# Output gates beside GLU and mLSTM, and S5 in rounds of three whole fp32 units

**Trace summary.** One profiled execution on the slowest core, in us unless ns is written; L12 is line 12 of the kernel. 1 busy time (PEld: TensorE's weight loads), 2 busy tenths in 40 slices (PEclk: granted clock), 3 DMA queues, 4 the chain that ended last, 5 costly groups with the idle time before them and its releaser, 6 DMA issues.

```text
span 3500.8 us, 50655 instructions
## 1 busy us (share of the span) xinstructions
PE 3351.7 (96%) x20740; PEld 2971.4 (85%) x20740; DVE 2260.2 (65%) x3099; ACT 1575.3 (45%) x2047; POOL 249.0 (7%) x153
## 2 busy tenths in 40 slices
PE   7998979999999988999888999999999999999998
PEld 7997768888888888888778988888888888888887
DVE  4654557654565456799446789877545566666665
ACT  3554436664444444222443444444445444444443
POOL 0000110000000002466000000000000000000001
PEclk9998999999999999999999999999999999999999
DMA  5553125666555554554334566666677777767664
GB/s 178 165 177 111 61 97 184 222 217 205 187 186 187 187 155 142 173 170 162 118 103 144 170 207 204 205 228 229 220 234 250 235 235 236 236 235 233 229 204 145
DMA packets 216432, 653.37 MB, mean 187 GB/s; under 512 B 37446, under 2 KB 56551, under 8 KB 214119
## 3 DMA queue, kind: packets, MB, share of 16 engines
q1 hardware_dynamic: 199736, 629.02, 55.1%
q10 hardware_dynamic: 16464, 21.11, 1.7%
HBM read 605.80 MB, written 44.24 MB: 186 GB/s over the span
## 4 chain that ended last, share of the span: by engine, by line
PE 82%; DVE 11%; ACT 3%; issue 1%; DMA 1%; ACTq 0%; POOL 0%; SPq 0%; POOLq 0%; DVEq 0%
PE psum L499 82%; DVE w_lo L1054 3%; ACT w_hi L1920 1%; ACT mixers L2098 1%; DVE mixers L1540 1%; DVE xs L1540 1%; DVE mixers L1422 1%; DVE xs L1090 1%; DVE x L1076 1%; DVE xs L1422 0%; DVE rstd L1070 0%; DMA raw<-in_w_in 0%; DMA raw<-in_w_v 0%; DVE routing L1782 0%; PE psum L503 0%
## 5 line engine op out<-in xcount | busy, mean ns | idle before, releaser
L499 PE MATMUL psum<-x,w_hi 128*128 128x512 f32 (+1 forms) x7744 | 2149.3, 349 | 74.0 <-DVE x L1076 37.4
L1054 DVE TENSOR_TENSOR w_lo<-raw,w_hi 128x1024 fp32r<-128x1024 f32 x1010 | 1258.6, 1247 | 1015.5 <-ACT w_hi L1920 1013.8
L1920 ACT ACTIVATE w_hi<-raw 128x1024 fp32r<-128x1024 f32 x1010 | 1067.9, 1058 | 1440.0 <-PE psum L499 1324.8
L499 PE MATMUL psum<-x,w_lo 128*128 128x256 f32 (+1 forms) x5920 | 1677.1, 283 | 0.0
L499 PEld LDWEIGHTS psum<-x,w_hi 128*128 128x128 f32 x7744 | 1361.0, 193 | 281.6 <-issue 50.8
L499 PEld LDWEIGHTS psum<-x,w_lo 128*128 128x128 f32 (+1 forms) x5920 | 1136.1, 192 | 0.4
L499 PE MATMUL psum<-expert_hidden,w_hi 128*128 128x512 f32 x1024 | 361.9, 397 | 0.0
L499 PE MATMUL psum<-mlp_hidden,w_hi 128*128 128x512 f32 x1024 | 361.9, 397 | 0.0
L499 PE MATMUL psum<-mlp_hidden,w_lo 128*128 128x256 f32 x1024 | 288.2, 281 | 0.0
L499 PE MATMUL psum<-expert_hidden,w_lo 128*128 128x256 f32 x1024 | 288.2, 281 | 0.0
L499 PEld LDWEIGHTS psum<-mlp_hidden,w_hi 128*128 128x128 f32 x1024 | 192.2, 188 | 47.6
(11 more groups left out here) (307 smaller groups left out, 2238.8 us busy)
## 6 DMA issues: line engine op xcount, KB each, us to landing
raw<-in_mlp_w SPq DMA_DIRECT2D x256, 512.0 KB, 3.6
raw<-in_peer_u SPq DMA_DIRECT2D x256, 512.0 KB, 4.1
raw<-in_peer_v SPq DMA_DIRECT2D x256, 512.0 KB, 4.0
raw<-in_w_in SPq DMA_DIRECT2D x128, 512.0 KB, 4.2
raw<-in_w_out SPq DMA_DIRECT2D x64, 512.0 KB, 3.6
raw<-in_ple_gate SPq DMA_DIRECT2D x32, 512.0 KB, 4.0
raw<-in_wq SPq DMA_DIRECT2D x32, 512.0 KB, 3.7
scratch_gelu<-expert_gelu SPq DMA_DIRECT2D x64, 256.0 KB, 2.2
```

What stands on the lines that cost most here:

```text
L499: return t.matmul(o, l, r, start=start, stop=stop)
L1054: v.tensor_tensor(lo, raw[:, m % SLOTS, 0:units[m][1]], hi.bitcast(F32), ALU.subtract).then_inc(*up(lo_made))
L1920: a.activation(halves_of(m)[0], raw[:, m % SLOTS, 0:units[m][1]], ACT.Copy).then_inc(*up(hi_made))
```

**Starting point.**

- time, median of 3: 3496.49 us (3493.54 to 3497.51)
- profiled execution: 3502.59 us, span 3500.8 us
- TensorE, VectorE, ScalarE, GpSimd busy in the span: 96%, 65%, 45%, 7%
- TensorE on the chain that ended last: 82%
- the 80 units beside S5, first to last: 1403.0 to 1692.2 us
- small gate product: 1692.2 to 1698.5 us
- GLU alone, to the first unit behind it: 1698.7 to 1710.5 us
- mLSTM beside 16 units, to the output product's second half: 1710.5 to 1811.9 us

**Task.**

```python
z = rmsnorm(h) @ w_in                       # 2048 x 5128
q, k, v, o, gates, u = split(z)             # 1024 each, gates 8, u 1024
qk = silu(causal_dwconv(concat(q, k)))
hm = mlstm_chunkwise(q, k, v, li, lf)       # 4 heads, chunks of 128
hm = head_rmsnorm(hm) * mlstm_norm_g * sigmoid(o)
# S5: 64 groups of 16 channels, 64 complex states each, a linear scan over time
s = scan(a, u @ b); y = re(s @ c) + d * u
ab = gelu(y) @ glu_w; ys = ab[:16] * sigmoid(ab[16:])     # GLU
h = h + concat(hm, ys) @ w_out
```

**Change tried.** The 16 units of the output gates leave the S5 stretch and are multiplied behind it, split, beside GLU and mLSTM, which are joined to one chain of steps; the 16 units of the output product follow and carry what is left of the chain. The other 64 units are all whole, in a new order, and an S5 round has three units: VectorE makes its two scans in one step, and the tables of S5 are loaded every third unit. GLU's result may be split into the activation buffer only when the output gates are done with it, and the sigmoid of the gates comes later on ScalarE.

```diff
--- before.py
+++ after.py
@@ -282,16 +282,20 @@
         g_sig = pairs_of(A["ple_gate"], 0, KT, "act")
 
 
-        WHOLE, WHOLE_TOKENS = (1,), (1, 3)
-        g_u2 = pairs_of(A["w_in2"], 32, 8, "act", whole_units=WHOLE)
-        g_qk2, g_v2, g_o2 = [], [], []
-        for p in range(8):
-            g_qk2 += pairs_of(A["w_in2"], 2 * p, 2, "act", whole_units=WHOLE)
-            if p < 4:
+
+        WHOLE, WHOLE_TOKENS = (0, 1), (0, 1, 2, 3)
+        BESIDE_S5 = (("u", 1), ("qk", 0), ("v", 0), ("qk", 1), ("u", 2), ("qk", 2), ("v", 1), ("u", 3), ("qk", 3), ("v", 2),
+                     ("qk", 4), ("qk", 5), ("v", 3), ("qk", 6), ("qk", 7))
+        g_u2, g_qk2, g_v2 = pairs_of(A["w_in2"], 32, 2, "act", whole_units=WHOLE), [], []
+        for kind, p in BESIDE_S5:
+            if kind == "u":
+                g_u2 += pairs_of(A["w_in2"], 32 + 2 * p, 2, "act", whole_units=WHOLE)
+            elif kind == "qk":
+                g_qk2 += pairs_of(A["w_in2"], 2 * p, 2, "act", whole_units=WHOLE)
+            else:
                 g_v2.append(plan_tokens(A["w_v2"][p], "act", WHOLE_TOKENS))
-            else:
-                g_o2 += pairs_of(A["w_in2"], 24 + 2 * (p - 4), 2, "act", whole_units=WHOLE)
         n_gates2 = plan(A["w_gates2"], KT * 8)
+        g_o2 = pairs_of(A["w_in2"], 24, 8, "act")
         g_out2_1 = pairs_of(A["w_out2"], 0, KT, "dve", halves=[1])
         g_out2_0 = pairs_of(A["w_out2"], 0, KT, "dve", halves=[0])
         g_wq = pairs_of(A["wq2"], 0, KT, "dve")
@@ -861,33 +865,35 @@
                         s5_out(p - 2)
                     yield
                     yield
-                    yield
                     if p + 1 < PAIRS:
                         inputs(p + 1)
                     yield
 
             beside = s5()
-            for i, g in enumerate(g_u2):
-                gemm(g, x2, AT_N2 if i == 0 else None, beside if i else None)
-            for p in range(8):
-                gemm(g_qk2[p], x2, between=beside)
-                if p < 4:
+            gemm(g_u2[0], x2, AT_N2)
+            for kind, p in BESIDE_S5:
+                if kind == "v":
                     gemm_tokens(g_v2[p], x2, beside)
                 else:
-                    gemm(g_o2[p - 4], x2, between=beside)
+                    gemm((g_u2 if kind == "u" else g_qk2)[p], x2, between=beside)
+            for _ in beside:
+                pass
             t.wait_ge(mean_made, 7)
             gemm_small(n_gates2, 8, 7, 2)
-            for _ in beside:
-                pass
-            t.wait_ge(glu_in, 1)
-            for f in range(8):
-                b = 3 + f % 2
-                if f >= 2:
-                    t.wait_ge(glu_out, f - 1)
-                else:
-                    t.wait_ge(s5_bu_taken, PAIRS)
-                mm(psum[:, b, 0:SEQ], glu_w[:, f, 0, :], u2[:, f, :], True, True)
-                mm(psum[:, b, SEQ:], glu_w[:, f, 1, :], u2[:, f, :], True, True).then_inc(glu_mm, 1)
+
+            def glu():
+                yield
+                t.wait_ge(glu_in, 1)
+                for f in range(8):
+                    b = 3 + f % 2
+                    if f >= 2:
+                        t.wait_ge(glu_out, f - 1)
+                    else:
+                        t.wait_ge(s5_bu_taken, PAIRS)
+                    mm(psum[:, b, 0:SEQ], glu_w[:, f, 0, :], u2[:, f, :], True, True)
+                    mm(psum[:, b, SEQ:], glu_w[:, f, 1, :], u2[:, f, :], True, True).then_inc(glu_mm, 1)
+                    if f % 2:
+                        yield
 
             def mlstm():
                 yield
@@ -971,7 +977,13 @@
                     if i % 4 == 3:
                         yield
 
-            beside = mlstm()
+            def both_mixers():
+                yield from glu()
+                yield from mlstm()
+
+            beside = both_mixers()
+            for g in g_o2:
+                gemm(g, x2, between=beside)
             for i, g in enumerate(g_out2_1):
                 gemm(g, x2, AT_S5 - 4 if i == 0 else None, beside)
             for _ in beside:
@@ -1557,14 +1569,12 @@
                     yield
                     if now:
                         scan(0)
+                        scan(1)
                     if p >= 2 and (p - 2) % 2:
                         f = (p - 2) // 2
                         v.wait_ge(s5_read_out, p - 1)
                         v.scalar_tensor_tensor(out=u2[:, f, :], in0=u2[:, f, :], scalar=col("s5_d", f),
                                                in1=psum[:, 5, 0:SEQ], op0=ALU.mult, op1=ALU.add).then_inc(*up(s5_y))
-                    yield
-                    if now:
-                        scan(1)
                     yield
 
             def conv(i):
@@ -1586,28 +1596,32 @@
                     yield
 
             beside, rest = s5(), iter(())
-            for i, g in enumerate(g_u2):
-                pass_units(g, *([beside] if i else []))
-            for p in range(8):
-                pass_units(g_qk2[p], beside, rest)
-                for _ in rest:
-                    pass
-                rest = convolve_pair(p)
-                pass_units(g_v2[p][0] if p < 4 else g_o2[p - 4], beside, rest)
+            pass_units(g_u2[0])
+            for kind, p in BESIDE_S5:
+                if kind == "qk":
+                    pass_units(g_qk2[p], beside, rest)
+                    for _ in rest:
+                        pass
+                    rest = convolve_pair(p)
+                else:
+                    pass_units(g_u2[p] if kind == "u" else g_v2[p][0], beside, rest)
             for _ in rest:
+                pass
+            for _ in beside:
                 pass
             small_copy(n_gates2, 8, 7)
             v.wait_ge(small_turned, 2)
             v.wait_ge(params2_in, params2_total)
             v.tensor_tensor(glf, psum[:, 7, SEQ:SEQ + 16], bg, ALU.add).then_inc(*up(gates2_made))
-            for _ in beside:
-                pass
-            for f in range(8):
-                v.wait_ge(glu_sig, f + 1)
-                v.tensor_tensor(y2[:, 8 + f, :], psum[:, 3 + f % 2, 0:SEQ], t1[:, SEQ * (f % 2):SEQ * (f % 2) + SEQ],
-                                ALU.mult).then_inc(*up(glu_out))
-            for i in range(8, KT, 2):
-                low_part(flat(y2[:, i:i + 2, :]), x2, i)
+
+            def glu():
+                yield
+                for f in range(8):
+                    v.wait_ge(glu_sig, f + 1)
+                    v.tensor_tensor(y2[:, 8 + f, :], psum[:, 3 + f % 2, 0:SEQ], t1[:, SEQ * (f % 2):SEQ * (f % 2) + SEQ],
+                                    ALU.mult).then_inc(*up(glu_out))
+                    if f % 2:
+                        yield
 
             def mlstm():
                 v.tensor_copy(sm[:, 14], xg).then_inc(*up())
@@ -1710,7 +1724,15 @@
                 v.wait_ge(*end_of(g))
                 v.tensor_tensor(hh, hh, whole(g), ALU.add).then_inc(*up(gemm_dve))
 
-            beside = mlstm()
+            def both_mixers():
+                yield from glu()
+                yield from mlstm()
+
+            beside = both_mixers()
+            for g in g_o2:
+                pass_units(g, beside)
+            for i in range(8, KT, 2):
+                low_part(flat(y2[:, i:i + 2, :]), x2, i)
             for i, g in enumerate(g_out2_1):
                 pass_units(g, beside)
                 onto_h(i, g)
@@ -2280,48 +2302,48 @@
                 square(flat(h[:, i:i + 2, :]))
             root()
             high_parts(x2, KT, keep=x_whole)
-            for i, g in enumerate(g_u2):
-                pass_units(g)
-                evict(g, flat(u2[:, 2 * i:2 * i + 2, :]))
+            pass_units(g_u2[0])
+            evict(g_u2[0], flat(u2[:, 0:2, :]))
 
             def conv(i):
                 a.wait_ge(*mine.now)
                 a.activation(qk[:, i, :], qk_pad[:, i % 4, 0:SEQ], ACT.Copy, scale=col("conv_qk", i)).then_inc(*up(conv_first))
 
...
             ahead(n_gates2)
-            a.wait_ge(s5_y, PAIRS // 2)
-            a.activation(flat(u2), flat(u2), ACT.Gelu).then_inc(*up(glu_in))
-            for f in range(8):
-                a.wait_ge(glu_mm, f + 1)
-                if f >= 2:
-                    a.wait_ge(glu_out, f - 1)
-                a.activation(t1[:, SEQ * (f % 2):SEQ * (f % 2) + SEQ], psum[:, 3 + f % 2, SEQ:],
-                             ACT.Sigmoid).then_inc(*up(glu_sig))
-            a.activation(flat(sig_o), flat(sig_o), ACT.Sigmoid).then_inc(*up(sig_o_made))
-            for i in range(8, KT, 2):
-                a.wait_ge(glu_out, i - 8 + 2)
-                high_part(flat(y2[:, i:i + 2, :]), x2, i)
+
+            def glu():
+                a.wait_ge(s5_y, PAIRS // 2)
+                a.activation(flat(u2), flat(u2), ACT.Gelu).then_inc(*up(glu_in))
+                yield
+                for f in range(8):
+                    a.wait_ge(glu_mm, f + 1)
+                    if f >= 2:
+                        a.wait_ge(glu_out, f - 1)
```

(35 more changed lines are left out.)

**Predicted.** TensorE was taken to set the pace beside S5, VectorE just behind. The terms, 5 + 6 + 2.5 - 8 - 3 - 3 = about -1 us, leaning towards more relief in mLSTM, gave 3493 us, range 3480 to 3507.

**Effect.** The edit hardly moved the run time (+0.31%).

The changed kernel takes 3506.39 us (median of 19, 3501.24 to 3511.84); the kernel before, run beside it, 3496.49 us (median of 19, 3491.43 to 3501.72). The ratio is 1.0031 with a 95% interval of 1.0024 to 1.0037: slower by 10 to 11 us. The execution profiled after took 3511.84 us with a span of 3510.0 us; both it and the one profiled before (3502.59 us) lie above their medians.

A forecast was written before the change was run, and what follows sets the result against it.

The forecast's parts named there:

- the price of a unit: Beside S5, a split unit was taken to cost TensorE 3.06 us and a whole fp32 one 3.27 us.
- the sum's 5 us for 24 units: TensorE beside S5 gains 5 us of work, as 24 of 80 units become whole at 0.21 us each.
- The forecast wait for VectorE: In the S5 rounds, TensorE waits 0.4 us a round, 6 us in all; VectorE's round put at 12 to 13 us.
- a round of 13.5 us held up by VectorE and GpSimd: Strongest way to slower: VectorE and GpSimd delay each other beside S5, 22 us of waiting against 6 booked, giving 3511 us.
- the 12.1 forecast: TensorE's S5 round of three whole units: 3 x 3.27 plus 2.3 us of S5 products, 12.1 us.
- 8 us from hiding GLU beside units: GLU stood alone for 11.8 us, 3.61 idle; its products, some 4 us, fill gaps beside units: 8 us gained.
- The 3 us of relief in mLSTM: In mLSTM, stalls mostly stay, but VectorE no longer waits for each output group: 3 us gained.
- The forecast 3 us from the granted clock: Units behind GLU first ran at a lower granted clock; without the gap at GLU's end, some 3 us gained.
- The new wait of 2.5 us at the end of the gate units: The last gate unit must end before GLU's result may overwrite the activations: 2.5 us lost.
- the extra relief in mLSTM: Beyond the sum of about -1 us, the forecast leaned towards a little more relief in mLSTM, saying 3493 us.

**Why the prediction was wrong.**

The prediction said 3493 us, 3.5 us faster, from 3480 to 3507, and gave slower by over 0.2% a chance of 0.22. The kernel takes 3506.39 us, at the upper edge of that range, and is slower: ratio 1.0031 (1.0024 to 1.0037).

**The main cause: a whole fp32 unit costs TensorE about 0.56 us more than a split one (3.44 against 2.88), and TensorE is the engine that is full beside S5.** Making only the 40 split units of the kernel before whole, with nothing moved, made it 3521.35 us against 3499.52 us, ratio 1.0059 (1.0042 to 1.0076); TensorE's round of four units grew from 15.10 to 16.28 us, 0.59 us for each of the two units. In the change the stretch beside S5 has 32 units whole that were split there. A pair of a whole and a split unit takes 6.32 us; without the output gates' eight pairs (50.6 us) the stretch of 300.42 us leaves 249.9 us for 64 units before, and the 64 take 266.9 us now. That is 17.0 us more, although TensorE stood idle 1.0 us less in the stretch (3.7 against 4.8 us): 18.0 us of work, 0.56 us for each of the 32.

**The step that failed was the price of a unit.** The prediction took 3.06 us for a split and 3.27 us for a whole unit from the start of one record to the start of the next, where the two kinds take turns. Only the sum of such a pair, 6.32 us, is sound. At a change of kind the first record of the split unit starts early, before the records of the whole unit end. The trace of the kernel before shows it:

```profile
1669.82 3.72 PE L499 MATMUL psum<-mixers,raw 128*128 128x256 f32 x16
1673.19 0.59 PE L499 MATMUL psum<-x,w_hi 128*128 128x256 f32 x2
1673.61 0.28 PE L499 MATMUL psum<-x,w_lo 128*128 128x256 f32 x1
1673.73 0.40 PE L499 MATMUL psum<-x,w_hi 128*128 128x256 f32 x2
1673.97 0.28 PE L499 MATMUL psum<-x,w_lo 128*128 128x256 f32 x1
```

The whole unit's records end at 1673.54 (1669.82 + 3.72), 0.35 us after the split unit has begun. The first weight tile of the split unit seems to take 0.54 us (1673.19 to 1673.73) and each later one 0.36. So 0.18 us of the whole unit's time was counted to the split one: 3.27 + 0.18 = 3.45 and 3.06 - 0.18 = 2.88. Units of one kind in a row give the same prices: eight whole ones after the change take 27.54 us, 3.44 each, and four split ones, in the run with GLU put back alone, 11.52 us, 2.88 each. They are 0.56 us apart, not 0.21. With that price the sum's 5 us for 24 units becomes 13, and the forecast 3501 us, slower.

A page of the Trainium skill, FP8 and Floating Point Precision, section TensorE Precision Notes, says that true fp32 takes four passes through the array. By that, 256 columns at 2.4 GHz would be 4 x 256 / 2.4 = 427 ns, an estimate from the page's rule; the trace agrees, with 3.44 / 8 = 430 ns for each weight tile at a granted clock of 1.00. The three products of a split unit would by the same reckoning be 320 ns if each takes one pass, which is an assumption of this estimate; the trace has 2.88 / 8 = 360. The pass count could have warned of the error: it puts the two kinds 0.11 us a tile apart, the prediction's prices only 0.03, and the traces 0.07.

**The forecast wait for VectorE did not come.** The prediction booked 6 us for TensorE waiting on VectorE in the short round, and named a round of 13.5 us held up by VectorE and GpSimd as the way to slower. The round became 12.82 us (3 x 3.44 and 2.5 us of S5 products), longer than the 12.1 forecast (3 x 3.27 and 2.3; the 2.3 came from putting all 80 units into the 289 us from 1403.0 on, which hold 78 of them). But TensorE was busy all of it, and VectorE waited for TensorE, 16.8, 16.1 and 12.5 us in its three largest such groups. The outcome was on the slower side by another cause than the one named. The danger was real only for a kernel that was not built: with half of the 64 units split in rounds of three, the time was 3550.19 us, and with a quarter of them 3537.80 us. These show that low parts do not fit the short round as this kernel is ordered. They do not explain the loss of the change itself.

**What the moved gates gave.** The output gates' 16 units were 50.6 us beside S5; behind it, GLU, mLSTM and the units together grew by 43.9 us. That is 6.7 us gained, and with 0.8 us more for the small product between them the sum is 17.0 - 6.7 + 0.8 = 11.1 us, as the stages show (420.16 to 431.30 us). Of the 6.7, 4.5 us are the price of a unit once more: eight gate units that were whole are split now, 16 x 2.88 = 46.1 us against 50.6. So 2.2 us are what the move itself brought, where the prediction had 8 + 3 + 3 - 2.5 = 11.5:

- The prediction expected 8 us from hiding GLU beside units. The mechanism was another, and some 5 us came: with GLU put back alone ahead of the gate units, its own products took 7.83 us, and the stretch was 431.14 us against 431.30 with GLU beside the units. What had gone was the wait of about 4 us between GLU and the output product (11.8 - 7.83), which needs GLU's result split; the gate units now stand between. Hiding GLU itself saved 0.9 us up to mLSTM's first wait, for TensorE is full beside units as well. By time, GLU alone was 3513.52 us, ratio 1.0046 (1.0032 to 1.0060); this overlaps the change's interval, and its trace has the extra time behind these stages, so a few microseconds stay open.
- The 3 us of relief in mLSTM did not come. TensorE's waits there were 21.7 us before and 22.3 after.
- The forecast 3 us from the granted clock did not come either. GLU's end no longer brings the lower clock, but it now comes behind mLSTM's first wait of 3.6 us. From GLU's first product to the output product's second half the clock was 0.90 of full over 157.1 us after; before, it was 0.98 over GLU's 11.8 us and 0.87 over the 101.4 us behind. By these numbers some 2 us more were lost to the clock after, an estimate.
- The new wait of 2.5 us at the end of the gate units did not show: mLSTM's products, 3.4 us from 1755.70 to 1759.10, fill that time.

```profile
1755.70 1.46 PE L503 MATMUL psum<-mixers 128*128 128x257 f32 x6
...
1759.10 0.49 PE L503 MATMUL psum<-x,w_hi 128*128 128x256 f32 x2
```

No idle time stands ahead of the product at 1759.10, the first of the output product. So the gains of the move were overstated by 9.3 us (11.5 forecast, 2.2 measured), and the 6 us booked for waits that never came made up for most of that. The two together leave about 3 us of the miss of 13 us; 2.5 us more are the extra relief in mLSTM that the forecast leaned towards beyond its sum, and the price of a unit is 8 us. It is the largest term, and it alone turns the forecast from faster to slower.

**What to carry to other kernels.**

Work that moves from an engine with room to one that is full is a loss, however neatly the rounds close: price each form of a product on the full engine first. Take that price from a run of units of one kind, or from a pair's sum and one kind alone, never from a start-to-start gap where two kinds alternate, and check it against the count of passes. When a serial stage is to be hidden, ask how much of it is work and how much is a wait for what comes next; another stage put behind it may remove the wait by itself.

**What the runs showed that was not expected.**

Splitting weights and the S5 chain did not mix in a short round, although no engine was full: with 16 of 64 units split, TensorE was busy 87.69 and VectorE 81.80 of 100 us, and the kernel was some 30 us slower than with none split. Why is not settled. The waits looked like a loop through the load queue, where a load of S5's tables waited for GpSimd ahead of the weights. But two units of delay on the table loads cut that wait from 67.5 to 14.3 us and the kernel only from 3537.80 to 3531.70 us: the queue then waited for TensorE to free a slot instead (262.1 us against 216.3).
